# Memory keys and values in products of 512 columns, in a hybrid decoder step on eight cores

## The chip, the cores and the metric

The kernel runs on the eight cores of one Trainium2 chip. Every core does the same program on its own block of 128 prompt positions and the four tokens of one decode sequence; all cores compute keys and values of the whole prompt. The metric is the device time of the slowest core, in microseconds. A core has five engines: TensorE (PE) for products, with its loads of stationary operands (PEld), VectorE (DVE), ScalarE (ACT), GpSimd (POOL), and SyncE (SP), which issues most DMAs. Each engine goes through its own queue in order; semaphores tie the queues.

## The reference, cut to what matters

One layer of a decoder with two token mixers side by side. The input projection gives queries, keys and values for an mLSTM matrix memory (mq, mk, mv, four heads of 128) and for forgetting attention (fq, fk, fv, eight heads of 64), gates, and the input gates of the merge (mo, ga, gb). All are float32.

```python
    z = rmsnorm(x, g_mix) @ w_in
    mk = mk.reshape(bn, t, H_M, DK_M) * K_SCALE_M
    mv = mv.reshape(bn, t, H_M, DV_M)
    ...
    c_new = decay[..., None, None] * c_st + jnp.einsum('bhs,bhsd,bhse->bhde', w_s, k, v)
    ...
        logits = jnp.einsum('bthd,bshd->bhts', qb, k).astype(jnp.float32) * F_SCALE
        logits = logits + fb.transpose(0, 2, 1)[..., None] - f_keys[:, :, None, :]
```

After the merge follow a SwiGLU feed-forward (g, u, dn) and a gated embedding (pg).

## The kernel before

**Units and pieces.** `_stream` (L63) lists the work of PE as units, each an accumulation into one PSUM bank, and the weights as pieces of 512 KB that SP loads from `stream`. fk, fv, mk and mv are computed exactly by splitting: ACT casts a piece to fp32r (`wh`), DVE or POOL computes the difference (`wl`, chosen by `lo_on_vector`, L254), and a product is done three times: wh with xh, wl with xh, wh with xl. For fv, mk and mv the tokens are the stationary side, and 256 columns (two heads) of the weights are the moving side. A half (`halves`, L69) is one such set of 256 columns: two pieces of four tiles each, eight units (one for each block of 128 positions, 8 tiles x 3 products = 24 products), and a unit for the decode tokens (fvs, mvs, mks: 16 products of 256 columns with 36 stationary columns). The order is fv 0, fv 1, mv 0, mk 0, mv 1, mk 1, then mo, ga, gb and so on, which take raw pieces without a split.

**Buffers.** There are three raw slots (`NR`) and four pairs of wh and wl (`NW`). From mo on, the room of wh and wl serves as eight more raw slots (3 to 10). A split waits until the piece four splits earlier has been used (`used_wait`, L519): that is the end of that piece's last unit, its decode unit. `ends_inside` (L152) marks pieces that PE releases inside a unit (semaphore `piece_mm`); before, these are only some of dn. Three banks (`UB`) are used in turn by the units; a unit waits for the evacuation of the third unit before it.

**Order.** `_steps` (L157) writes one list of steps, STEPS, that every engine goes through, each taking the steps that concern it. Behind a unit stand first its loads and splits, then the small stages that are put there:

```python
        steps.append(("unit", n))
        steps += stream.get(n, ())
        steps += after.get(n, ())
```

`put_at(unit, 4, ...)` puts a stage between the tiles 3 and 4 of a unit. `at[p]` (L227) is the unit behind which the split of piece p is placed. The stages are: rows 0 to 9 (ten steps on DVE that make the rows of the gates; `running` is rows 6 and ends with the row `mout`, `biases` is rows 9 and sets `rows_done`); cols (PE turns the row `rr` into columns, ACT takes exponentials, DVE makes `rcolw`, by which mk is scaled); then for each of eight heads logits (PE, then DVE adds the bias `nF` and finds the maximum, then ACT takes the exponential), turn (PE transposes, ACT copies to `pT`) and values (PE, then DVE divides); cprev (PE, products of mk and mv); and behind mo the stages of the memory (mscores, mweights, mvalues).

**Behind the memory units.** `own` (L640) loads xg2 once values 7 is done. `later` (L644, L706) waits for the last decode unit: SP then loads mB and stx, and POOL issues four indirect gathers (kvg). mscores on POOL (L712) waits for mB and builds E; ACT takes the exponentials of E and mB; mweights on DVE (L1161) stands behind the evacuation of ga(0) and makes `dn`; PE asks for `dn` at mvalues 0 (L1487), behind ga(2).

Of the kernel before, what the change touches and what calls it, by code (L numbers as in the profile page):

```python
# [27 lines left out]
P = 128  # L28
# [34 lines left out]
def _stream():  # L63
# [23 lines left out]
    for half in range(2):  # L87
        halves("mv", half)
        halves("mk", half)
# [26 lines left out]
UNIT = {u[:2] if u[0] not in ("fk", "fv", "mk", "mv") else u[:3]: n for n, u in enumerate(UNITS)}  # L116
DOWN = next(n for n, p in enumerate(PIECES) if p[0] == "dn")
LATE = PIECES.index(("mo", 0))
SPLIT = [n for n, p in enumerate(PIECES) if p[0] in ("fk", "fv", "mk", "mv")]
# [11 lines left out]
KV_END = UNIT[("mks", 1)]  # L131
EARLY_END = UNIT[("mvs", 1)]
# [19 lines left out]
def ends_inside(p):  # L152

    return DOWN <= p < DOWN + NFF and (p - DOWN + 1) * 8 % NFF != 0


def _steps():  # L157
# [52 lines left out]
    stream, at = {KV_END: [("later", 0)]}, {}  # L210
# [43 lines left out]
def lo_on_vector(p):  # L254

    return ORDER[p] < 3 or p % 2 == 1


def program(nc, a, o):

    ctx = ExitStack()
    with ctx:
# [69 lines left out]
        raw += [at(f"raw{NR + n}", split_base + i * PIECE * 4, [P, PIECE]) for n, i in enumerate((0, 1, NW, NW + 1, 2, 3, NW + 2, NW + 3))]  # L332
# [76 lines left out]
        top[0] = m_base  # L409
        lff = take("lff", [HF, TW])  # L410
# [3 lines left out]
        assert top[0] <= m_base + (NB - 1) * 2 * DM * 4  # L414
# [67 lines left out]
        normx_mm, r_done = sem("normx_mm"), sem("r_done")  # L482
        gx_done, soft_done, rows_done, rows_out, mrows_in = sem("gx_done"), sem("soft_done"), sem("rows_done"), sem("rows_out"), sem("mrows_in")
# [84 lines left out]
        def _(sp):  # L568
# [1051 lines left out]
```

## Time and profile before

| | us |
|---|---|
| median of 3 runs | 507.88 (507.86 to 507.91) |
| profiled execution | 508.84 |
| its span, slowest core (core 3) | 506.7 |
| spans of all cores | 503.5 to 506.7 |
| PE busy | 499.9 (99%) |
| PEld busy | 476.2 (94%) |
| DVE, ACT, POOL busy | 187.2, 108.8, 49.3 |
| DMA moved | 86.48 MB, mean 171 GB/s |

The span runs from the first to the last instruction of a core; the time of the execution holds some 2 us more around it. Busy times of PE come from records whose ends are modelled, so that overlapping products count as one; the distance of starts tells what a product costs. The chain of waits follows the last instruction back to what released it.

### The profile page before, as it was taken

To read this page: it belongs to the slowest core of one execution; us is meant where nothing else is said; L and a number is where in the kernel's file an instruction comes from. 1 tells how busy PE (TensorE), PEld (TensorE's weight loads), DVE (VectorE), ACT (ScalarE), POOL (GpSimd) and SP (SyncE) were. 2 spreads that over 40 slices of the span, in tenths; PEclk is the share of its full clock that TensorE was granted. 3 is DMA by queue.
4 is the path that set the end of the run, shared out by engine and by line. 5 is a ranking of instruction groups with operands and counts; after the bars stand their busy time and mean duration, and the time that the engine had idled before them with its cause. 6 is when DMAs were issued, how large, how long until landed. Compare 5 with 4: busy or idle time off the path is not lost.

```text
span 506.7 us, 9294 instructions; the slowest of 8 cores (503.5 to 506.7 us)
## 1 busy us (share of the span) xinstructions
PE 499.9 (99%) x3992; PEld 476.2 (94%) x3992; DVE 187.2 (37%) x424; ACT 108.8 (21%) x169; POOL 49.3 (10%) x89
## 2 busy tenths in 40 slices
PE   7999999999999999999999999999999999999997
PEld 7999989999998888998889987999999999999997
DVE  2964426556963434423233352335221111110005
ACT  4945335112103112011110111300220000010012
POOL 2001001010101001000003300000401111111210
PEclk9899999999999999999999999999999999999999
DMA  7991302011033211312503999657999898998931
GB/s 210 318 320 55 112 37 83 1 44 41 25 94 96 84 43 41 125 43 53 198 0 102 279 331 344 194 174 228 289 337 300 292 292 294 291 295 291 294 133 44
DMA packets 26584, 86.48 MB, mean 171 GB/s; under 512 B 4496, under 2 KB 5788, under 8 KB 26544
## 3 DMA queue, kind: packets, MB, share of 16 engines
q1 hardware_dynamic: 25968, 83.78, 51.2%
q0 software_dynamic: 576, 2.11, 1.4%
q8 instruction: 32, 0.52, 0.4%
q14 instruction: 8, 0.07, 0.1%
HBM read 84.23 MB, written 1.65 MB: 169 GB/s over the span
## 4 chain that ended last, share of the span: by engine, by line
PE 97%; DMA 2%; SPq 0%; ACT 0%; DVE 0%; issue 0%; ACTq 0%
PE unit_bank L1244 42%; PE unit_bank L1297 27%; PE unit_bank L1257 7%; PE small_bank L1416 3%; PE unit_bank L1305 2%; DMA xraw<-in_xT 2%; PE logit_pair L1395 2%; PE logit_pair L1257 1%; PE turn_pair L1403 1%; PE logit_pair L1385 1%; PE logit_pair L1396 1%; PE small_bank L1426 1%; PE turn_pair L1452 1%; PE turn_pair L1244 1%; PE logit_pair L1244 1%; PE turn_pair L1257 1%
## 5 line engine op out<-in xcount | busy, mean ns | idle before, releaser
L1297 PE MATMUL unit_bank<-wh,xh 128*128 128x256 f32 (+1 forms) x384 | 110.4, 287 | 0.0
L1297 PE MATMUL unit_bank<-wh,xl 128*128 128x256 f32 (+1 forms) x384 | 108.3, 282 | 0.0
L1297 PE MATMUL unit_bank<-wl,xh 128*128 128x256 f32 (+1 forms) x384 | 108.3, 282 | 0.0
L1244 PE MATMUL unit_bank<-x5g,raw 128*128 128x132 f32 x832 | 94.1, 276 | 0.0
L1244 PEld LDWEIGHTS unit_bank<-x5g,raw 128*128 128x128 f32 x832 | 93.8, 190 | 0.0
L1297 PEld LDWEIGHTS unit_bank<-wh,xh 128*128 128x128 f32 x384 | 72.4, 189 | 0.1
L1297 PEld LDWEIGHTS unit_bank<-wl,xh 128*128 128x128 f32 x384 | 72.3, 188 | 0.0
L1297 PEld LDWEIGHTS unit_bank<-wh,xl 128*128 128x128 f32 x384 | 72.3, 188 | 0.0
L1244 PEld LDWEIGHTS unit_bank<-xg,raw 128*128 128x128 f32 x320 | 37.8, 190 | 4.9 <-issue 2.9
L1244 PE MATMUL unit_bank<-xg,raw 128*128 128x132 f32 x320 | 41.4, 282 | 0.2 <-issue 0.2
L1244 PE MATMUL unit_bank<-hid,raw 128*128 128x132 f32 x352 | 39.8, 276 | 0.0
L1244 PEld LDWEIGHTS unit_bank<-hid,raw 128*128 128x128 f32 x352 | 39.7, 190 | 0.0
L689 POOL TENSOR_TENSOR wl<-raw,wh 128x1024 fp32r<-128x1024 f32 (+1 forms) x6 | 14.5, 2410 | 185.1 <-ACT wh L756 185.1
L821 ACT ACTIVATE lg<-lg,nb 128x1024 f32<-128x1024 f32 x8 | 9.2, 1152 | 82.8 <-DVE nb L1135 82.8
L1257 PE MATMUL unit_bank<-xh,wh 128*128 128x344 f32 (+1 forms) x72 | 23.6, 330 | 2.1 <-ACT xh L781 2.0
L1257 PE MATMUL unit_bank<-xh,wl 128*128 128x344 f32 (+1 forms) x72 | 23.1, 321 | 0.0
L1054 DVE TENSOR_TENSOR xres<-unit_bank,xres 128x132 f32<-128x132 f32 x16 | 4.7, 296 | 49.0 <-PE unit_bank L1244 49.0
L756 ACT CAST wh<-raw 128x1024 fp32r<-128x1024 f32 (+2 forms) x16 | 15.9, 1040 | 29.1 <-PE unit_bank L1305 27.8
L871 ACT ACTIVATE zg<-zg 128x132 f32<-128x132 f32 x22 | 6.9, 312 | 69.2 <-DVE zg L1062 69.2
L1257 PE MATMUL unit_bank<-xl,wh 128*128 128x344 f32 (+1 forms) x72 | 20.9, 327 | 0.0
L1062 DVE TENSOR_TENSOR zg<-unit_bank,rB 128x132 f32<-128x132 f32 x22 | 6.5, 295 | 33.3 <-PE unit_bank L1244 33.3
L1062 DVE TENSOR_TENSOR zu<-unit_bank,rB 128x132 f32<-128x132 f32 x22 | 6.5, 295 | 33.1 <-PE unit_bank L1244 33.1
(310 smaller groups left out, 668.0 us busy)
## 6 DMA issues: line engine op xcount, KB each, us to landing
raw<-in_stream SPq DMA_DIRECT2D x125, 512.0 KB, 5.5
xraw<-in_xT SPq DMA_DIRECT2D x8, 514.0 KB, 12.7
oraw<-in_stream SPq DMA_DIRECT2D x8, 512.0 KB, 9.2
nF<-scratch_fb SPq DMA_DIRECT2D x8, 512.0 KB, 3.8
raw<-in_w_fg SPq DMA_DIRECT2D x2, 544.0 KB, 6.1
mB<-scratch_mrows SPq DMA_DIRECT2D x1, 792.0 KB
xg<-in_x_own SPq DMA_DIRECT2D x1, 528.0 KB, 3.4
xres<-in_x_own SPq DMA_DIRECT2D x1, 528.0 KB, 16.1
```

Source lines behind the costliest of these rows:

```text
L689: nc.gpsimd.tensor_tensor(wl[ORDER[p] % NW][:, 0:w], raw[slot(p)][:, 0:w], wh[ORDER[p] % NW][:, 0:w].bitcast(F32), ALU.subtract).then_inc( ...
L756: nc.scalar.copy(wh[ORDER[p] % NW][:, lo:w], raw[slot(p)][:, lo:w]).then_inc(w_hi, 1)
L821: nc.scalar.activation(lg[:], lg[:], ACT.Exp, bias=nb[:, i % 2:i % 2 + 1]).then_inc(exp_done, 1)
L871: nc.scalar.activation(zg[:, c % 2], zg[:, c % 2], ACT.Silu).then_inc(silu_done, 1)
L1062: nc.vector.tensor_tensor((zg if what == "g" else zu)[:, c % 2], cols, rB5[:], ALU.mult).then_inc(unit_out, 1)
L1244: ins = nc.tensor.matmul(bank(n)[:, 0:TO], whole(p)[:, first:first + P], x[:, k], start=k == 0, stop=k == len(tiles) - 1)
L1257: ins = nc.tensor.matmul(bank(n)[:, 0:hi - lo], s, m[:, k, lo:hi], start=k == 0 and j == 0, stop=k == KC - 1 and j == 2)
L1297: ins = nc.tensor.matmul(bank(n)[:, 0:w], s, m[:, cols], start=k == 0 and j == 0, stop=k == KC - 1 and j == 2)
L1305: ins = nc.tensor.matmul(bank(n)[0:SW, 0:w], x_dec[:, k], m[:, cols], start=k == 0 and j == 0, stop=k == KC - 1 and j == 1)
L1385: ins = nc.tensor.matmul(out, blk[:], squares, start=True, stop=True)
L1395: nc.tensor.matmul(L0[:], q, kT[rows, i // 2, 0:512], start=True, stop=True)
L1416: ins = nc.tensor.matmul(SB[:, 0:P], V[:, j, i // 2].rearrange("p s d -> p (s d)")[:, first:first + P], pT[:, j * P:(j + 1) * P], start=j ...
```

## The change

mv and mk of one half become one kind, mb: keys and values of two heads stand side by side in 512 columns, in four quarter pieces of two tiles each (`memory`). A unit is 8 tiles x 3 products of 512 columns, there are eight units and one decode unit (mbs) for each half, and the decode units of fv and mb stand two places earlier, behind the sixth unit. A unit is evacuated by two DVE instructions, keys and values. Quarters 0 to 2 of mb, and the first piece of fv's half 1, are released inside the last unit (`piece_mm`), and their successors' splits are placed one unit earlier than the release, except for quarter 2 of half 1. The stages are placed at every half of a wide unit: the even ones between tiles 3 and 4, the odd ones behind it; cprev 0 stands behind mb(0,7). rows 6 signals `rr_done`, and cols waits for that in place of `rows_done`. The evacuation of mb(0,0) is held until cols has made `rcolw`. The slots 3 to 10 for mo 3, ga 0 and so on are loaded as the last unit, mb(1,7), releases the quarters, in place of the end of mvs and mks; slots 0 to 2 as the differences that read them are done. The scaling of xg2 (`scale`) moves into mb(1,7). In the cut diff lines with only "..." stand for what is left out.

```diff
-        UNITS.append((kind + "s", half, 0, pair))
+            if i == NB - 3:
+                UNITS.append((kind + "s", half, 0, pair))
+
+    def memory(half):
+        four = list(range(len(PIECES), len(PIECES) + 4))
+        PIECES.extend([("mb", half, q) for q in range(4)])
+        for i in range(NB):
+            UNITS.append(("mb", half, i, four))
+            if i == NB - 3:
+                UNITS.append(("mbs", half, 0, four))
...
-        halves("mv", half)
-        halves("mk", half)
+        memory(half)
...
 def ends_inside(p):
 
+    if PIECES[p][0] == "mb":
+        return PIECES[p][2] < 3
+    if PIECES[p][:2] == ("fv", 1):
+        return PIECES[p][2] == 0
     return DOWN <= p < DOWN + NFF and (p - DOWN + 1) * 8 % NFF != 0
+
+
+def late_user(p):
+
+    if slot(p) < NR:
+        return max(i for i in SPLIT if ORDER[i] % NR == slot(p))
+    return SPLIT[-NW + (slot(p) - NR) // 2]
...
-    for n, unit in enumerate([("fv", 1, i) for i in (1, 3, 4, 5, 6, 7)] + [("mv", 0, i) for i in (0, 1, 2, 3)]):
+    for n, unit in enumerate([("fv", 1, i) for i in (1, 2, 3, 4, 5, 6)]):
         put(unit, ("rows", n))
-    put(("mv", 0, 4), ("cols", 0))
+    put_at(("mb", 0, 0), 4, ("rows", 6))
+    put(("mb", 0, 0), ("rows", 7))
+    put_at(("mb", 0, 1), 4, ("cols", 0), ("held", UNIT["mb", 0, 0]))
+    put(("mb", 0, 1), ("rows", 8))
+    put_at(("mb", 0, 2), 4, ("rows", 9))
     stages = [(s, g) for g in range(HF) for s in ("logits", "turn", "values")]
-    slots = [(kind, half, i) for half in range(2) for kind in ("mv", "mk") for i in range(NB)]
     for n, stage in enumerate(stages):
-        put(slots[n + (7 if n >= 13 else 6)], stage)
-    put(slots[-1], ("own", 0))
-    put(("mv", 1, 0), ("cprev", 0))
+        at_slot = n + 6
+        unit = ("mb", at_slot // 16, at_slot % 16 // 2)
+        if at_slot % 2:
+            put(unit, stage)
+        else:
+            put_at(unit, 4, stage)
+    put_at(("mb", 1, NB - 1), 4, ("scale", 0))
+    put(("mb", 0, NB - 1), ("cprev", 0))
...
-            free = -1 if p < LATE else (EARLY_END if slot(p) < NR + 4 else KV_END)
+            free = -1 if p < LATE else at[late_user(p)] if slot(p) < NR else LAST_UNIT[late_user(p)] - ends_inside(late_user(p))
...
-                at[p] = max(reached, LAST_UNIT[SPLIT[ORDER[p] - NW]], at[SPLIT[ORDER[p] - 1]])
+                old = SPLIT[ORDER[p] - NW]
+                at[p] = max(reached, LAST_UNIT[old] - (ends_inside(old) and PIECES[p][1:] != (1, 2)), at[SPLIT[ORDER[p] - 1]])
...
 def lo_on_vector(p):
 
+    if PIECES[p][0] == "mb":
+        return PIECES[p][2] % 2 == 1 - PIECES[p][1]
...
-                        sp.wait_ge(unit_mm, (EARLY_END if slot(p) < NR + 4 else KV_END) + 1)
+                        if slot(p) < NR:
+                            lo_wait(sp, late_user(p))
+                        else:
+                            used_wait(sp, late_user(p))
...
-                own.step(nc.vector.tensor_scalar(mout[:], mrows[:, 2, P - 1::DS], -1.0, None, ALU.mult))
+                nc.vector.tensor_scalar(mout[:], mrows[:, 2, P - 1::DS], -1.0, None, ALU.mult).then_inc(rr_done, 1)
...
+                    keys, values = (ps[:, j * 256:(j + 1) * 256].rearrange("p (h d) -> p h d", h=2) for j in range(2))
+                    if r == NB - 1:
+                        nc.vector.tensor_scalar(mko[:, 2 * c:2 * c + 2], keys, rcolk[:, r:r + 1], None, ALU.mult)
+                    else:
+                        nc.vector.tensor_tensor(mk[:, r], keys, rcolw[:, r, 2 * c:2 * c + 2].unsqueeze(2).to_broadcast([P, 2, DM]), ALU.mult)
                     dst = mvo[:, 2 * c:2 * c + 2, 0:DM] if r == NB - 1 else mv[:, r, :, 0:DM]
-                    nc.vector.tensor_scalar(dst, heads, rcol[:, r:r + 1], None, ALU.mult).then_inc(unit_out, 1)
-                elif what in ("fvs", "mks", "mvs"):
-                    dst = {"fvs": tok_s[:, 256 * c:256 * c + 256], "mks": mk_s[:, 2 * c:2 * c + 2, :], "mvs": mv_s[:, 2 * c:2 * c + 2, 0:DM]}[what]
+                    nc.vector.tensor_scalar(dst, values, rcol[:, r:r + 1], None, ALU.mult).then_inc(unit_out, 1)
...
-                elif kind == "unit":
+                elif kind == "held" or kind == "unit" and i != UNIT["mb", 0, 0]:
                     evac(i)
...
+            def wide_unit(n, upto=None):
+
+                _what, _c, r, pieces = UNITS[n]
+                begin, end = done_tiles.get(n, 0), upto or KC
+                done_tiles[n] = end
+                for k in range(begin, end):
+                    hi, lo = piece(pieces[k // 2])
+                    cols = slice(k % 2 * 512, (k % 2 + 1) * 512)
+                    xs = [b[:, k, r * P:(r + 1) * P] for b in (xh, xl)]
+                    for j, (s, m) in enumerate(((xs[0], hi), (xs[0], lo), (xs[1], hi))):
+                        ins = nc.tensor.matmul(bank(n)[:, 0:512], s, m[:, cols], start=k == 0 and j == 0, stop=k == KC - 1 and j == 2)
+                    if r == NB - 1 and k in (1, 3, 5):
+                        ins.then_inc(piece_mm, 1)
+                if end == KC:
+                    ins.then_inc(unit_mm, 1)
...
+                        if c == 1 and r == NB - 1 and k == 3:
+                            ins.then_inc(piece_mm, 1)
...
-                    pe.wait_ge(rows_done, 1)
+                    pe.wait_ge(rr_done, 1)
...
-                    out_wait(pe, "mks", i)
+                    out_wait(pe, "mb", i, NB - 2)
...
```

In STEPS the part around the change of halves then reads, in order: tiles 0 to 3 of mb(0,6), logits 2, the rest of mb(0,6), split of quarter 0 and of quarter 1 of half 1, load of its quarter 3, turn 2, tiles 0 to 3 of mb(0,7), values 2, the rest of mb(0,7), split of quarters 2 and 3, loads of mo 0 to 2, logits 3, cprev 0. The part at the end reads: mb(1,6), own, loads of mo 3 and ga 0 to 4, values 7, tiles 0 to 3 of mb(1,7), scale, the rest, later, loads of ga 5 and 6, mo(0).

## Rows read from the trace of the kernel before

**Rows 1.** Page, part 1: busy us (share of span) and instructions of each engine.
```profile
PE 499.9 (99%) x3992; PEld 476.2 (94%) x3992; DVE 187.2 (37%) x424; ACT 108.8 (21%) x169; POOL 49.3 (10%) x89
```

**Rows 2.** Chain of waits in time order: start us, us, engine, tile, line, count.
```profile
65.64 7.55 PE unit_bank L1257 x48
...
131.28 1.87 PE unit_bank L1305 x16
...
173.96 0.90 PE turn_pair L1403 x8
174.86 2.84 PE unit_bank L1297 x24
177.70 1.78 PE small_bank L1416 x16
...
273.85 2.04 PE unit_bank L1244 x16
...
284.75 7.40 PE unit_bank L1244 x64
292.15 0.89 PE turn_pair L1490 x4
```

**Rows 3.** Timeline of PE, normx: start us, us, engine, line, operation, out<-in, count.
```profile
38.23 0.40 PE L1334 MATMUL turn_pair<-sum_lo,ones 128*128 128x512 f32 x1
38.47 0.40 PE L1333 MATMUL small_bank<-sum_hi,ones 128*128 128x512 f32 x1
...
38.94 0.17 PE L1333 MATMUL turn_pair<-sum_hi,ones 128*128 128x4 f32 x1
```

**Rows 4.** Timelines of ACT, POOL, DVE at splits; in brackets idle before, releaser.
```profile
200.27 1.98 ACT L756 CAST wh<-raw 128x1024 fp32r<-128x1024 f32 x2
203.32 1.01 ACT L826 COPY pT<-turn_pair 128x1024 f32<-128x1024 f32 x1 [1.08 <-PE turn_pair L1403]
...
201.37 2.38 POOL L689 TENSOR_TENSOR wl<-raw,wh 128x1024 fp32r<-128x1024 f32 x1 [36.21 <-ACT wh L756]
...
202.27 2.56 DVE L1082 TENSOR_TENSOR wl<-raw,wh 128x1024 fp32r<-128x1024 f32 x1 [1.42 <-ACT wh L756]
```

**Rows 5.** Timeline of SP's issues, loads of mo 3 and ga 0 to 2.
```profile
237.74 2.10 SPq L595 DMA_DIRECT2D raw<-in_stream  x4
```

**Rows 6.** Timelines of POOL, ACT, DVE from the gathers to dn, 272 to 312 us.
```profile
273.98 1.11 POOL L710 DMA_INDIRECT kvg<-in_cache,gather  x1 [70.22 <-PE unit_bank L1305]
...
279.86 1.27 POOL L716 TENSOR_TENSOR E<-mB,maskT 128x512 f32<-128x512 f32 x1 [1.15 <-DMA mB<-scratch_mrows]
...
283.48 1.07 ACT L838 ACTIVATE mB<-mB 128x1056 f32<-128x1056 f32 x1
...
288.80 0.70 DVE L1163 TENSOR_TENSOR qs<-zq,mB 128x528 f32<-128x528 f32 x1
...
291.50 0.16 DVE L1173 TENSOR_TENSOR dn<-dn,sw_s 4x16 f32<-4x16 f32 x1
```

**Rows 7.** DMA queues in 241:246, 274:280, 280:288: packets, MB, share (q0 gathers).
```profile
q1 hardware_dynamic: 506, 1.86, 97.9%
...
q1 hardware_dynamic: 238, 1.00, 56.2%
...
q1 hardware_dynamic: 329, 1.12, 49.9%
q0 software_dynamic: 287, 1.09, 47.1%
```

**Rows 8.** Timeline of DVE, first and last of the nine instructions of `running`.
```profile
138.40 0.67 DVE L954 TENSOR_SCALAR rr<-rr,mxz 4x896 f32<-4x896 f32 x1
...
141.17 0.16 DVE L962 TENSOR_SCALAR mout<-mrows 4x2 f32<-4x2 f32 x1
```

**Rows 9.** Groups of PE by shape: count | busy us, mean ns of one | idle.
```profile
L1297 PE MATMUL unit_bank<-wh,xh 128*128 128x256 f32 x320 | 91.7, 287 | 0.0
...
L1305 PE MATMUL unit_bank<-wh,x_dec 128*36 128x256 f32 x40 | 9.8, 284 | 0.0
```

More of the change, by code:

```diff
@@ L115 @@
 _stream()
-UNIT = {u[:2] if u[0] not in ("fk", "fv", "mk", "mv") else u[:3]: n for n, u in enumerate(UNITS)}
+UNIT = {u[:2] if u[0] not in ("fk", "fv", "mb") else u[:3]: n for n, u in enumerate(UNITS)}
 DOWN = next(n for n, p in enumerate(PIECES) if p[0] == "dn")
 LATE = PIECES.index(("mo", 0))
-SPLIT = [n for n, p in enumerate(PIECES) if p[0] in ("fk", "fv", "mk", "mv")]
+SPLIT = [n for n, p in enumerate(PIECES) if p[0] in ("fk", "fv", "mb")]
 ORDER = {p: i for i, p in enumerate(SPLIT)}
@@ L130 @@
 OUT_ORDER = [n for i in range(PARTS) for n in (i, PARTS + i)] + list(range(2 * PARTS, len(UNITS)))
-KV_END = UNIT[("mks", 1)]
-EARLY_END = UNIT[("mvs", 1)]
+KV_END = UNIT[("mb", 1, NB - 1)]
 FK = [PIECES.index(("fk", 0, part)) for part in range(2)]
@@ L208, in _steps @@
     put(("pg", 1), ("sum6", 0))
-    stream, at = {KV_END: [("later", 0)]}, {}
+    stream, at = {KV_END: [("later", 0)], KV_END - 1: [("own", 0)]}, {}
     reached = -1
@@ L408, in program @@
         assert v_end >= xraw_end
-        top[0] = m_base
-        lff = take("lff", [HF, TW])
+        mv_base = v_end - (NB - 1) * 2 * (DM + 1) * 4
+        top[0] = m_base + 4 * 2 * DM * 4
         cm = take("cm", [HM, TO])
@@ L413, in program @@
         lf_own = take("lf_own", [HF, TO])
-        assert top[0] <= m_base + (NB - 1) * 2 * DM * 4
+        assert top[0] <= mv_base
+        top[0] = mv_base + 3 * 2 * (DM + 1) * 4
+        lff = take("lff", [HF, TW])
+        assert top[0] <= v_end
         top[0] = v_base
@@ L482, in program @@
         normx_mm, r_done = sem("normx_mm"), sem("r_done")
+        rr_done = sem("rr_done")
         gx_done, soft_done, rows_done, rows_out, mrows_in = sem("gx_done"), sem("soft_done"), sem("rows_done"), sem("rows_out"), sem("mrows_in")
@@ L706, in _ @@
                 elif kind == "later":
-                    unit_wait(pool, "mks", 1)
+                    unit_wait(pool, "mb", 1, NB - 1)
                     pool.wait_ge(idx_done, 1)
@@ L1008, in evac @@
                                             ALU.mult).then_inc(unit_out, 1)
-                elif what == "mk":
+                elif what == "mb":
                     if c == 0 and r == 0:
+                        nc.vector.memset(mv_s[:, :, DM:], 1.0)
+                    if c == 0 and r == 3:
                         dve.wait_ge(rows_out, 48)
-                    heads = ps[:, 0:256].rearrange("p (h d) -> p h d", h=2)
-                    if r == NB - 1:
-                        nc.vector.tensor_scalar(mko[:, 2 * c:2 * c + 2], heads, rcolk[:, r:r + 1], None, ALU.mult).then_inc(unit_out, 1)
-                    else:
-                        nc.vector.tensor_tensor(mk[:, r], heads, rcolw[:, r, 2 * c:2 * c + 2].unsqueeze(2).to_broadcast([P, 2, DM]), ALU.mult).then_inc(unit_out, 1)
-                elif what == "mv":
-                    if c == 0 and r == 0:
-                        nc.vector.memset(mv[:, :, :, DM:], 1.0)
-                        nc.vector.memset(mv_s[:, :, DM:], 1.0)
                     if c == 0 and r == NB - 1:
@@ L1096, in _ @@
                     rows(i)
-                elif kind == "own":
+                elif kind == "scale":
                     dve.wait_ge(own2_in, 16)
@@ L1289, in unit @@
                     own_unit(n, [(pieces[0], k * P) for k in range(KC)], xg if n < START else xg2, upto=upto)
-                elif what in ("fv", "mk", "mv"):
+                elif what == "mb":
+                    wide_unit(n, upto)
+                elif what == "mbs":
+                    pe.wait_ge(x_dec_done, 1)
+                    for k in range(KC):
+                        for j, m in enumerate(piece(pieces[k // 2])):
+                            ins = nc.tensor.matmul(bank(n)[0:SW, 0:512], x_dec[:, k], m[:, k % 2 * 512:(k % 2 + 1) * 512], start=k == 0 and j == 0, stop=k == KC - 1 and j == 1)
+                    ins.then_inc(unit_mm, 1)
+                elif what == "fv":
                     w = 256 + (GATES if (what, c) == ("fv", 0) else 0)
@@ L1297, in unit @@
                             ins = nc.tensor.matmul(bank(n)[:, 0:w], s, m[:, cols], start=k == 0 and j == 0, stop=k == KC - 1 and j == 2)
+                        if c == 1 and r == NB - 1 and k == 3:
+                            ins.then_inc(piece_mm, 1)
                     ins.then_inc(unit_mm, 1)
-                elif what in ("fvs", "mks", "mvs"):
+                elif what == "fvs":
                     pe.wait_ge(x_dec_done, 1)
@@ L1545, in piece @@
     def piece(kind, c, part=0):
-        if kind in ("fk", "fv", "mk", "mv"):
+        if kind == "mb":
+            both = _np.concatenate([w_in[part * 256:(part + 1) * 256, OFF[m] + 256 * c:OFF[m] + 256 * (c + 1)] for m in ("mk", "mv")], 1)
+            return both.reshape(2, P, 512).transpose(1, 0, 2).reshape(P, D)
+        if kind in ("fk", "fv"):
             lo = OFF[kind] + 256 * c
```

27 lines of the change are left out of this document (18 added, 9 removed).

## The prediction, made before the changed kernel was run

> **What bounds the kernel now.** I read the page first: TensorE (PE) is busy 99% of the span [rows 1], and no other engine comes near. Then the chain of waits in order of time: from the first product to the end it stays on PE, piece behind piece. In the part that is changed a unit of 24 products of 256 columns takes 2.84 us, 118.3 ns a product, and the next stage follows without a hole [rows 2]. So a change there counts by what it takes off PE's own queue and by any wait that it puts into it. For the waits I then read the timelines of ScalarE (ACT), VectorE (DVE), GpSimd (POOL) and of the DMA queue where the pieces are prepared, and the DMA view of the stage behind the memory units.
>
> **The products.** 32 units of 24 products (mv and mk, two halves, 8 blocks) become 16 units of 24: 768 products of 256 columns become 384 of 512. The trace has 512-column products of the same type, each with its own stationary load, in `normx`: three spacings between 38.23 and 38.94 make 0.71 us, 237 ns each [rows 3]. By the trend of the width, 344 columns take 7.55/48 = 157.3 ns [rows 2], which is 0.443 ns a column over 256, and 512 would take 118.3 + 256 x 0.443 = 232 ns. A pair of the old ones takes 236.6. The gain is between -0.4 and 4.9 ns a pair, -0.2 to 1.9 us in all; I take 234.5 ns, between the two, so 2.1 x 384 = 0.8 us. The four decode units of 16 products at 1.87 us [rows 2] become two of 16 at 16 x 0.2345 = 3.75: 7.48 against 7.50, nothing.
>
> **The quarter pieces at the change of halves.** A wide unit needs all four buffers of wh and wl, so the four quarters of half 1 can only replace those of half 0 inside the last unit of half 0, mb(0,7), as `wide_unit` releases them after tiles 1, 3 and 5. `_steps` appends behind each unit first `stream` and then `after`, and `at[p]` puts the splits of the quarters 0 and 1 behind the unit before, mb(0,6). ACT's queue there reads: cast of quarter 0, cast of quarter 1, copy of pT for turn 2. PE's reads: turn 2, tiles 0 to 3 of mb(0,7), values 2, tiles 4 to 7. The cast of quarter 1 waits for the end of tile 3. Values 2 waits for the copy of pT, which is queued behind that cast. So PE comes to values 2 at the very moment that ACT may begin the cast. Two casts took 1.98 us and the copy of pT took 1.01 [rows 4]; PE stands for 0.99 + 1.01 and three hand-overs, for which I allow 0.2 us as an estimate: **2.2 us** (2.0 to 2.4). Before, the casts stood behind the decode unit and the copy had a whole unit of cover. It is not below nothing: nothing else in PE's queue can run in that time. Queued on ACT behind it is only the rest of the same chain; DVE waits for the cast of quarter 0 and has no other due work.
>
> **The loads behind the memory units.** Before, mo 3 and ga 0 to 2 were loaded at the end of the mvs unit of half 1 (issue at 237.74 [rows 5]), long ahead. Now mo 3 and ga 0 to 4 (slots 3 to 8, the wh and wl buffers) can only be loaded as mb(1,7) releases the quarters, and SP issues them ahead of mB, which `later` issues behind the unit. So six loads of 0.524 MB, 3.15 MB in all, now stand in one queue ahead of mB. Let V be the end of values 7 and M the start of mo(0): M = V + 24 x 0.2345 = V + 5.6.
> What mB may take: before, M was 273.85 [rows 2]; POOL could use mB at 279.86, the exponentials of mB ended at 284.55, DVE worked on the weights from 288.80 to 291.66 [rows 6], and PE asked for them (mvalues 0) at 292.15 = M + 18.3 [rows 2]. From mB to the last exponential lie 4.69 us, in DVE 2.86, so mB may come as late as M + 18.3 - 4.69 - 2.86 = M + 10.75 at no cost.
> When it comes: the four loads issued at 237.74 moved 1.86 of their 2.10 MB between 241 and 246 [rows 7], so the bulk began some 3 us after the issue and ran at 0.372 MB/us. The first of the six is released after tile 1, issued at V + 1.6, and moves from V + 4.6. Alone, the six take 8.5 us and mB's 0.81 MB 2.2: V + 15.3 = M + 9.7, in time by 1.0. But `later` also starts POOL's four gathers of the cache. Before, the first was issued at 273.98; until 280 no packet of that queue moved, and from 280 to 288 it took 47.1% against 49.9% of SP's queue, which moved 1.12 MB in 8 us, 0.14 MB/us [rows 6, 7]. Now they would begin at V + 11.9. By then SP has moved 7.3 x 0.372 = 2.72 MB, 1.24 are left, and at 0.14 they take 8.9 us: mB at V + 20.8 = M + 15.2, and PE stands 4.4 us at mvalues 0. Bounds: 0 and 4.4. I take **2.8 us**, nearer to the shared end, since that sharing is measured between these two queues, but below it, since the start after 3 us is the slowest that this trace has for such a load. Everything behind mvalues 0 moves with PE; there is no later slack on PE to give it back.
>
> **Edits at nothing, with their cover.** *Quarters 2 and 3 of half 0.* The first half of fv(1,7) ends some 131.8; ACT casts quarter 2 in 1.0, POOL takes 2.4 for its difference [rows 4], to about 135.3. PE asks for it 12 products into mb(0,0), at 133.15 + 2.8 = 136.0. DVE's difference of quarter 3 comes about 1.1 behind POOL's end, as a DVE difference did that met POOL's (204.83 against 203.75) [rows 4], so at 136.5, and PE asks at 137.4. Cover 0.7 and 0.9; what is later than that is paid once. *The held evacuation.* `running` took 2.93 us [rows 8]; behind the difference it ends near 139.5, and PE asks for it (`rr_done`) 36 products into the wide units, at 141.6: 2 us to spare. The held evacuation follows at about 144, while PE needs its bank at mb(0,3), near 150.6. Behind it on DVE wait only the evacuation of mb(0,1) and the last rows. *Wide evacuations* are the same two DVE instructions per block, now in a row, and a unit of 5.6 us covers them. *The stages* (logits, turn, values) keep their number; a half unit between them is 2.81 us where a unit was 2.84, worth at most 8 x 0.03 = 0.2 us if an exponential ends last there. *mo 3 and ga 0 to 2 themselves* land some 9 us ahead of their units, the first of which is asked for at 284.75 = M + 10.9 [rows 2]. *The decode units moved two places up* change no length.
>
> **Sum.** -0.8 + 2.2 + 2.8 = +4.2 us. The profiled execution took 508.84, so 513.0 for one like it; the median of the three runs shown is 507.88, 0.96 lower, and on it the forecast is **512.1 us**.
>
> **The rivals.**
> *Only the first wait.* The gathers stay behind what SP has queued: before, their first packet also came just as mB and its neighbour were through [rows 7]. Then mB comes at M + 9.7 and costs nothing: -0.8 + 2.2 = +1.4, **509.3**. Against it: the queues shared evenly as soon as both moved.
> *Faster: the stationary loads set the spacing.* If a product of 256 columns is spaced by its stationary load (PEld is busy 94% [rows 1]) and not by its columns, then half the loads free PE, and 512 columns at the granted full clock of 2.4 GHz take 213 ns. Then 23.3 ns x 384 = 8.9 us are gained, and with both waits it is -3.9: **504.0**. It is faster by over 1 us as soon as a product is under 236.6 - 6.0/0.384 = 221 ns. Against it: the decode products have a stationary side of 36 columns and take 1.87/16 = 117 ns all the same [rows 2, 9], and the 512-column rows show 237 [rows 3]. The Trainium skill, "TensorE: Matmul & The Clock Gate", section "Back-to-back issue gap", speaks in this direction: in a stream of stationary loads and products it states about 131 ns for a product of 512 columns, by which the change would gain 384 x 105.6 = 40 us; the rows at 237 ns differ from it, and the sum goes by the rows.
> *Neither wait.* ACT or the queue isn't held as I read it, and only the narrow gain stays: -0.8, **507.1** (-1.9 to +0.2).
> *Only the second wait:* -0.8 + 2.8 = +2.0, **509.9**.
> *More waits.* Both at their upper ends and the covers of 0.7 and 0.9 us gone: 0.2 + 2.4 + 4.4 + up to 1, about +7.5, **515.4**.
>
> **How the numbers follow.** Chances: the forecast 0.58, only the first wait 0.17, faster by the spacing 0.06, neither wait 0.07, only the second 0.06, more waits 0.06. A measurement of this kernel can tell about 0.2%, 1.0 us, from no change. Faster by more than that: the spacing and a third of "neither", 0.08. Within it: the rest of "neither" and the lower edge of "only the first wait", 0.09. Slower: 0.83. The range from 509.0 to 514.6 takes in the forecast with the bounds of its second wait, and both cases of one wait; it leaves out the spacing, neither wait and the worst, 0.19.
>
> **What would show it.** Products: starts of the 512-column products 232 to 237 ns apart. First wait: a hole of about 2 us on PE ahead of values 2, ended by ACT's copy of pT, with both casts just ahead of it on ACT. Second: POOL's E waiting for mB until M + 12 or later, and PE idle ahead of mvalues 0. The forecast is wrong if PE's records run through at values 2, or if mB lands by M + 10.

## The result, and the profile after

The changed kernel takes 524.39 us in the median of 4 runs (521.34 to 525.34), the kernel before 507.87 (507.09 to 507.91). The ratio is 1.0316, with a 95% interval from 1.029 to 1.0343: 16.5 us slower, where 512.1 was forecast with a range from 509.0 to 514.6. The profiled execution took 523.86. Four of the experiments' runs fell on chips where the kernel before took 540 to 545 us as well, at granted clocks of 0.92 to 0.95; of those only the waits are used.

The page of the changed kernel: its span and part 1, to be laid beside [rows 1].

```profile
span 521.7 us, 8462 instructions; the slowest of 8 cores (516.0 to 521.7 us)
...
PE 500.8 (96%) x3576; PEld 453.4 (87%) x3576; DVE 182.9 (35%) x430; ACT 109.0 (21%) x169; POOL 50.3 (10%) x89
```

PE is busy for about as long as before, but in a span 15 us longer: it stands. Two places make nearly all of it, and the clock behind the second adds the rest. The first is values 2, at the change of halves; timelines of PE and of ACT on core 4 (the slowest): start, duration, engine, line, operation, and in brackets the idle time and its releaser.

```profile
189.84 0.40 PE L1331 MATMUL unit_bank<-wh,xh 128*128 128x512 f32 x1
190.08 0.40 PE L1331 MATMUL unit_bank<-wl,xh 128*128 128x512 f32 x1
190.32 0.39 PE L1331 MATMUL unit_bank<-wh,xl 128*128 128x512 f32 x1
192.81 2.05 PE L1484 MATMUL small_bank<-pT,V 128*128 128x128 f32 x16 [2.10 <-ACT pT L862]
...
189.40 1.05 ACT L792 CAST wh<-raw 128x1024 fp32r<-128x1024 f32 x1 [2.63 <-PE unit_bank L1331]
190.80 1.05 ACT L792 CAST wh<-raw 128x1024 fp32r<-128x1024 f32 x1 [0.35 <-PE unit_bank L1331]
191.75 1.01 ACT L862 COPY pT<-turn_pair 128x1024 f32<-128x1024 f32 x1
```

The two casts stand ahead of the copy, the second cast begins only after tile 3, and values 2 follows the copy. From 190.32 to 192.81 are 2.49 us where a product takes 0.23: 2.26 us lost, on all eight cores alike. Before, values followed turn and unit without a hole [rows 2].

The second place is mvalues 0. Timelines of core 4 again, of SP, POOL, ACT, DVE and PE in that order; they answer to [rows 5] and [rows 6].

```profile
267.95 0.33 SPq L679 DMA_DIRECT2D xg<-in_x_own  x1
269.30 4.54 SPq L631 DMA_DIRECT2D raw<-in_stream  x6
273.90 0.69 SPq L683 DMA_DIRECT2D mB<-scratch_mrows  x1
...
273.75 1.12 POOL L746 DMA_INDIRECT kvg<-in_cache,gather  x1 [71.83 <-PE unit_bank L1331]
...
294.74 1.26 POOL L752 TENSOR_TENSOR E<-mB,maskT 128x512 f32<-128x512 f32 x1 [16.14 <-DMA mB<-scratch_mrows]
...
298.35 1.06 ACT L874 ACTIVATE mB<-mB 128x1056 f32<-128x1056 f32 x1
...
302.37 0.15 DVE L1215 TENSOR_TENSOR dn<-dn,sw_s 4x16 f32<-4x16 f32 x1
...
273.30 1.96 PE L1286 MATMUL unit_bank<-xg,raw 128*128 128x132 f32 x16
...
284.06 7.47 PE L1286 MATMUL unit_bank<-xg,raw 128*128 128x132 f32 x64
302.58 1.69 PE L1558 MATMUL turn_pair<-dn,ones 128*128 128x264 f32 x3 [11.06 <-DVE dn L1215]
```

mo(0) starts at 273.30 (M). PE is through with its units 18.2 us later, at 291.5, as before. But mB, issued at 273.90, reaches POOL only at 294.74 = M + 21.4, and PE waits for `dn` for 11.1 us; on the eight cores the wait is 8.0 to 11.1 us. The DMA queues of core 4 between 269 and 279 and between 279 and 294.7 us (packets, MB, share of the 16 engines; q1 is SP's, q0 the gathers'), to be laid beside [rows 7]:

```profile
q1 hardware_dynamic: 679, 2.53, 81.1%
...
q0 software_dynamic: 3, 0.01, 0.4%
...
q1 hardware_dynamic: 658, 2.44, 52.7%
q0 software_dynamic: 557, 2.05, 45.4%
```

Until 279 SP's queue has the engines for itself. From then on the gathers take nearly half, and SP moves 0.155 MB/us. The near-even shares, 52.7% and 45.4%, agree with the Trainium skill, "DMA: Bandwidth & Descriptors", section "Queues, rings and completion order": each DMA engine goes round between the queues that have work, packet by packet.

The third cost is behind the hole. First the windows of core 4 (busy time of PE, PEld, DVE, ACT, POOL, then PE's granted clock, DMA share, GB/s), then three pieces of its chain of waits.

```profile
280.00:291.40 11.40, 11.40 (x106) 10.99 (x104) 1.36 (x5) 0.58 (x1) 0.00 (x0) 1.00 0.98 282
...
294.80:302.40 7.60, 0.00 (x0) 0.00 (x0) 2.92 (x7) 1.71 (x3) 5.08 (x6) 0.50 1.01 359
302.60:311.80 9.20, 9.20 (x35) 8.31 (x36) 1.74 (x5) 0.67 (x2) 0.00 (x0) 0.50 0.79 267
312.00:320.00 8.00, 8.00 (x59) 6.59 (x59) 5.86 (x8) 0.64 (x1) 0.00 (x0) 1.00 0.35 119
```

```profile
304.71 1.76 PE unit_bank L1286 x8
...
308.36 1.97 PE unit_bank L1286 x8
...
316.24 1.00 PE unit_bank L1286 x8
```

While PE stands, its granted clock falls to 0.50, that is 1.2 GHz, and on core 4 stays there for 9 us after PE runs again: eight products take 1.97 us where they take 1.00 at 2.4 GHz. It fell in this hole on all eight cores, and on the other seven lasted 3.2 to 5.0 us beyond it. Behind the hole at values 2 it fell on three (1, 6 and 7), for about 3 us.

**The account** of the slowest core, core 4 after (521.7) against core 3 before (506.7), is cut at the first transpose of the gates, which starts at 111.3 after and at 112.9 before, and at mvalues 0. The changed kernel's core is there 1.6 us earlier. From there until PE asks for mvalues 0 are 180.24 us against 179.11: +1.13, the 2.26 of the first hole less what the products gave. The second hole is +11.06. From mvalues 0 to the end are 219.14 against 214.75: +4.39, and half of the 9.2 us at half clock is 4.6. The sum is the 15.0 between the spans.

### The profile page after: what moved, and what is told of

Its sections match the earlier page's. It is cut to its first block and busy times, and to the rows that moved or that the text cites. A ratio compares the mean times of both kernels' runs of the same rounds, so it can differ in the third digit from the quotient of the medians.

```text
span 521.7 us, 8462 instructions; the slowest of 8 cores (516.0 to 521.7 us)
## 1 busy us (share of the span) xinstructions
PE 500.8 (96%) x3576; PEld 453.4 (87%) x3576; DVE 182.9 (35%) x430; ACT 109.0 (21%) x169; POOL 50.3 (10%) x89
## 5 line engine op out<-in xcount | busy, mean ns | idle before, releaser
L1331 PE MATMUL unit_bank<-wh,xh 128*128 128x512 f32 x128 | 52.6, 411 | 0.0
L1331 PE MATMUL unit_bank<-wl,xh 128*128 128x512 f32 x128 | 50.7, 396 | 0.0
L1331 PE MATMUL unit_bank<-wh,xl 128*128 128x512 f32 x128 | 50.4, 394 | 0.0
L1286 PEld LDWEIGHTS unit_bank<-xg,raw 128*128 128x128 f32 x320 | 39.7, 198 | 4.7 <-issue 2.5
L1363 PE MATMUL unit_bank<-wh,xh 128*128 128x272 f32 (+1 forms) x128 | 36.8, 287 | 0.0
L1363 PE MATMUL unit_bank<-wh,xl 128*128 128x272 f32 (+1 forms) x128 | 36.5, 285 | 0.0
L1363 PE MATMUL unit_bank<-wl,xh 128*128 128x272 f32 (+1 forms) x128 | 36.4, 285 | 0.0
L1331 PEld LDWEIGHTS unit_bank<-wh,xl 128*128 128x128 f32 x128 | 24.2, 189 | 5.7
L1331 PEld LDWEIGHTS unit_bank<-wh,xh 128*128 128x128 f32 x128 | 24.2, 189 | 4.8
L1331 PEld LDWEIGHTS unit_bank<-wl,xh 128*128 128x128 f32 x128 | 24.1, 189 | 4.6
L1363 PEld LDWEIGHTS unit_bank<-wh,xh 128*128 128x128 f32 x128 | 24.2, 189 | 0.1
L1363 PEld LDWEIGHTS unit_bank<-wl,xh 128*128 128x128 f32 x128 | 24.1, 188 | 0.0
L1363 PEld LDWEIGHTS unit_bank<-wh,xl 128*128 128x128 f32 x128 | 24.1, 188 | 0.0
```

The costliest lines, as they stand in the source:

```text
L1286: ins = nc.tensor.matmul(bank(n)[:, 0:TO], whole(p)[:, first:first + P], x[:, k], start=k == 0, stop=k == len(tiles) - 1)
L1331: ins = nc.tensor.matmul(bank(n)[:, 0:512], s, m[:, cols], start=k == 0 and j == 0, stop=k == KC - 1 and j == 2)
L1363: ins = nc.tensor.matmul(bank(n)[:, 0:w], s, m[:, cols], start=k == 0 and j == 0, stop=k == KC - 1 and j == 2)
```

## The experiments

**Take the first wait away.** Behind mb(0,6) the stages come ahead of the splits, so that ACT copies pT for turn 2 before the two casts; nothing else changes.

```diff
-        steps += stream.get(n, ())
-        steps += after.get(n, ())
+        parts = [stream.get(n, ()), after.get(n, ())]
+        for part in parts[::-1] if n == UNIT["mb", 0, NB - 2] else parts:
+            steps += part
```

> Behind mb(0,6) the stage turn 2 stands ahead of the splits of quarters 0 and 1, so ACT copies pT before it casts; all else as in the changed kernel. Queue theory: the hole of 2.5 us ahead of values 2 goes, and with it the stretch at half clock that some cores show after it: 521.5 to 522.3, with the long hole at mvalues 0 as before. Rival (the hole comes from the release of the quarters or from the transposes, not from the copy's place): the hole stays and the time is 524.4 within 1 us.

Measured: 522.24 us (521.69 to 523.08), 1.0259 [1.0208, 1.031] of the kernel before. The hole at values 2 is gone on every core. What is left of the waits on its slowest core (5), from the list of PE's waits between 60 and 480 us (total, times, longest):

```profile
PE turn_pair L1559 <- DVE dn L1216: 10.3, 1, 10.3
```

So ACT's order alone made the first hole, and the second does not depend on it.

**Take the second wait away.** Of the six loads only mo 3 and ga 0 stay ahead of mB; ga 1 to 4 are issued behind it, as the last unit ends.

```diff
-            free = -1 if p < LATE else at[late_user(p)] if slot(p) < NR else LAST_UNIT[late_user(p)] - ends_inside(late_user(p))
+            free = -1 if p < LATE else at[late_user(p)] if slot(p) < NR else LAST_UNIT[late_user(p)] - (ends_inside(late_user(p)) and slot(p) < NR + 2)
```

> Only mo 3 and ga 0 stay ahead of mB; ga 1 to ga 4 are issued behind mB and stx; all else as in the changed kernel. Place theory (mB is late because six loads stand ahead of it in SP's queue and four gathers share the rate): E on POOL starts by M + 7, the hole at mvalues 0 and the stretch at half clock behind it are gone, 524.4 - 11 - 4.5 = 509 within 1 us. Rival (the stage has too many bytes, whatever their order): the hole moves to ga 1 to ga 4, whose pieces now come late, 514 to 520. Second rival (half clock comes with the wide products and not with the hole): the hole goes, the half clock stays, about 513.

Measured: 513.95 us, 1.0096 [1.0065, 1.0128]. Timeline of POOL on core 1, then a window of core 0 behind the first hole:

```profile
284.39 1.26 POOL L752 TENSOR_TENSOR E<-mB,maskT 128x512 f32<-128x512 f32 x1 [3.27 <-DMA mB<-scratch_mrows]
```

```profile
195.00:198.60 3.60, 3.60 (x15) 3.12 (x14) 1.24 (x2) 0.00 (x0) 0.34 (x1) 0.53 0.15 60
```

E comes in time, PE runs through at mvalues 0, and the half clock behind it is gone too. So that clock was the hole's doing. The time is 5 us above the expected 509; the kernel before took 1.1 us more on this chip than where 509 was worked out, and the traces show three further costs. On five of eight cores the clock now fell behind the first hole (core 0: 0.53 in the second row), which adds 1.6 us: from the transposes of the gates to values 7 these take 157.9 us, the other three 156.3. The loads moved behind mB make holes of their own on five cores, 0.6 to 1.8 us in all. And six cores ran for over 3 us at half clock behind a wait for `xh` at the start of the span, where one did in the kernel before and none in the changed one; this edit does not touch that place.

**Take both away.**

> Both edits together. Place and queue theories: no hole is left, and what stays of the change is the gain of the products, 0.8 to 1.3 us: 506.6 to 507.1, so 0.2% under the kernel before. Bytes rival: 512 or more. If the two holes were all but a wide unit gains nothing: 507.9.

Measured: 509.57 us, 1.0009 [0.9987, 1.0032]: the kernel before, within what can be told. The expected 0.2% under it did not come; where it went is taken up below. On the same chip the first wait, put back, costs 513.95 - 509.57 = 4.4 us, and the second 522.24 - 509.57 = 12.7. Each is more than its hole (2.26; 7.4 to 10.4 in that run), in part by what the clock then takes. No core has the hole at values 2 or at mvalues 0 any more; the largest that remain, on the cores 6 and 5:

```profile
PE unit_bank L1287 <- DMA raw<-in_stream: 1.6, 2, 1.1
...
PE unit_bank L1287 <- issue: 1.2, 1, 1.2
```

**The products alone.** As the last, but each product of 512 columns is issued as two of 256, each with its own stationary load.

```diff
-                        ins = nc.tensor.matmul(bank(n)[:, 0:512], s, m[:, cols], start=k == 0 and j == 0, stop=k == KC - 1 and j == 2)
+                        for side in range(2):
+                            half = slice(cols.start + side * 256, cols.start + (side + 1) * 256)
+                            ins = nc.tensor.matmul(bank(n)[:, side * 256:(side + 1) * 256], s, m[:, half], start=k == 0 and j == 0 and side == 0, stop=k == KC - 1 and j == 2 and side == 1)
```

> As the kernel with both edits, but each product of 512 columns is issued as two of 256, so 384 products more, each with its own stationary load; order, pieces and evacuations are the same. By columns (118.3 ns against 234.5 a pair of them): 0.8 us more than the kernel with both edits, 0.8 to 1.3 with what the trace of the changed kernel shows. Rival (the stationary load sets the spacing): 8.9 us more. Rival (width is worth nothing): the same within 0.3 us.

Measured: 511.18 us, 1.0038 [1.0014, 1.0062]; 1.6 us above the run before. Timelines of PE on core 6 from a transpose of the gates to values 7, first with 512 columns, then with two times 256:

```profile
113.07 0.21 PE L1436 MATMUL turn_pair<-ident,gt_s 4*96 4x4 f32 x1
...
264.39 1.95 PE L1485 MATMUL small_bank<-pT,V 128*128 128x128 f32 x16
```

```profile
113.66 0.20 PE L1438 MATMUL turn_pair<-ident,gt_s 4*96 4x4 f32 x1
...
266.10 1.95 PE L1487 MATMUL small_bank<-pT,V 128*128 128x128 f32 x16
```

151.32 us against 152.44: the width is worth 1.1 us over the 15 units in between, 3.1 ns a pair (1.1 to 1.5 us on all eight cores). Neither 8.9 us nor nothing.

**What delays mB: its own queue or the gathers?** The changed kernel, with POOL's gathers moved behind its work on E; the six loads stay ahead of mB.

```diff
-                elif kind == "later":
-                    unit_wait(pool, "mb", 1, NB - 1)
-                    ...
                 elif kind == "mscores":
                     ...
+                    unit_wait(pool, "mb", 1, NB - 1)
+                    pool.wait_ge(idx_done, 1)
+                    for j in range(PAGES):
+                        pool.indirect_dma_start(...)
```

> As the changed kernel, but POOL issues the four gathers of the cache only behind its work on E, so mB has the transfers to itself and the six loads. This tells the loads ahead of mB from the sharing with the gathers. Sharing theory: the six loads alone take mB to M + 10 or 11, so the hole at mvalues 0 shrinks from 11 us to under 1.5 and the half clock there goes; the gathers now end late and PE waits for them at the page's transposes in ga 5, by 0 to 5 us: 510 to 515. Rival (six loads ahead are enough by themselves): E starts at M + 17 or later and the hole stays over 6 us.

Measured: 521.5 us, 1.0274 [1.0254, 1.0294]. The hole at mvalues 0 shrinks to 4.4 us or less, and is gone on core 2. Waits of PE on core 0, then its timeline of POOL:

```profile
PE small_bank L1509 <- DMA kvg<-in_cache,gather: 4.4, 1, 4.4
PE turn_pair L1557 <- DVE dn L1214: 2.5, 1, 2.5
```

```profile
294.20 1.12 POOL L754 DMA_INDIRECT kvg<-in_cache,gather  x1 [0.67 <-POOL E_s L749]
```

E starts 11.3 to 15.0 us after the start of mo(0), where it started 18.4 to 21.4 us after it with the gathers. So the gathers made most of the hole (8.0 to 11.1 us with them), and the six loads alone the rest. But the gathers now come too late for the page transposes in ga 5, which wait 2.4 to 4.8 us on seven cores, and the clock falls behind that hole instead (core 0: 0.50 from 311.2 to 317.8): the time missed the expected 510 to 515, and what happened lies between the two theories.

**Towards a version that beats both.** Both waits taken away, and POOL's gathers wait for mo(0), so that they share with fewer of the loads.

```diff
-                    unit_wait(pool, "mb", 1, NB - 1)
+                    unit_wait(pool, "mo", 0)
```

> As the kernel with both edits (copy of pT ahead of the casts; ga 1 to ga 4 behind mB), but POOL issues the gathers behind mo(0) in place of mb(1,7), 2 us later, so that mB, ga 1 and ga 2 are through before the gathers take their share. Place theory: the waits of about 1.3 us for ga 2 or ga 3, which some cores showed with both edits, go: about 1 us less than that kernel and 0.3 to 0.5% under the kernel before on the same chip. Rival (the stage has too many bytes): the wait moves to ga 4, ga 5 or the transposes of the pages, no faster than with both edits.

Measured: 508.65 us, 1.0006 [0.9993, 1.0019]. The waits for ga 2 and ga 3 are gone, as the place theory had it; its 0.3 to 0.5% under the kernel before is not. Six cores run without a hole from 60 us on; the two that started late stand at mo(0). Timelines of core 2, one of these, from the issue of xg2 to mo(0), then of core 0:

```profile
267.30 0.33 SPq L680 DMA_DIRECT2D xg<-in_x_own  x1
...
272.56 1.26 DVE L1142 TENSOR_TENSOR xg<-xg,gcol 128x1056 f32<-128x1056 f32 x1 [4.03 <-DMA xg<-in_x_own]
...
273.92 2.04 PE L1287 MATMUL unit_bank<-xg,raw 128*128 128x132 f32 x16 [1.12 <-issue]
...
265.45 0.33 SPq L680 DMA_DIRECT2D xg<-in_x_own  x1
...
268.79 1.26 DVE L1142 TENSOR_TENSOR xg<-xg,gcol 128x1056 f32<-128x1056 f32 x1 [2.10 <-DMA xg<-in_x_own]
```

xg2 takes 5.3 us on the late core and 3.3 on the early one. The next kernel tests one reason, the large loads beside it: SP waits until xg2 has landed before it issues the loads of mo 3 and ga 0, and the gathers wait for mo(1).

```diff
                     sp.dma_start(xg2[:], a["x_own"]).then_inc(own2_in, 16)
+                    sp.wait_ge(own2_in, 16)
...
-                    unit_wait(pool, "mo", 0)
+                    unit_wait(pool, "mo", 1)
```

> Both holes are mended as in the run before it, and in addition SP waits until xg2 has landed before it issues the loads of mo 3 and ga 0 to 4, and POOL's gathers wait for mo(1) in place of mo(0), 2 us later. In the run without this the late cores (2 and 4) stood 1.5 to 1.6 us at mo(0), xg2 taking 5.3 us from its issue to its scaling where the early cores took 3.4, while the early cores ended about 1.3 us ahead of the kernel before. Theory A: the late core's xg2 is slowed by the loads that the other cores already run. Then the hole at mo(0) is gone on every core, the slowest core is about 1.3 us ahead of the kernel before, and the time is 0.2 to 0.3% under it (506.3 to 506.8 where the kernel before takes 507.7). Theory B: xg2 is slow on a late core for another reason, or the loads, which start 2 us later, now come too late: ga 3 landed only 0.4 us ahead of its use before, so a hole of about 1.5 us stands at ga 3 or the hole stays at mo(0), and the time is within 0.2% of the kernel before.

> The kernel of the run before this one again (xg2 landed before SP issues the loads of mo 3 and ga 0 to 4, gathers behind mo(1)), on another chip: on the first all executions, those of the kernel before too, took 540 us, at granted clocks of 0.93 to 0.95. Theory A, the late core's xg2 is slowed by the loads that the other cores already run: no hole at mo(0) on any core, the slowest core about 1.3 us ahead of the kernel before, time 0.2 to 0.3% under it. Theory B, xg2 is slow for another reason or the cost moves to the loads, which start 2 us later: a hole of about 1.5 us at mo(0) or at ga 2 or ga 3, time within 0.2% of the kernel before.

> Both holes mended, SP waiting for xg2 before the loads of mo 3 and ga 0 to 4, gathers behind mo(1): the same kernel as in the two runs on the chip that took 540 us for every kernel, for a chip that takes about 508 us for the kernel before. Theory A, the late core's xg2 is slowed by the loads that the other cores already run: no hole at mo(0) on any core, the slowest core about 1.3 us ahead of the kernel before, time 0.2 to 0.3% under it. Theory B, xg2 is slow for another reason or the cost moves to the loads, which start 2 us later: a hole of about 1.5 us at mo(0) or at ga 2 or ga 3, time within 0.2% of the kernel before.

Measured: 540.56 us (540.45 for the kernel before) and 540.62 (540.22) on the first chip, then 508.99, 1.0006 [0.998, 1.0031], on another. There core 4, one of the late ones, and POOL of core 0:

```profile
267.00 0.33 SPq L680 DMA_DIRECT2D xg<-in_x_own  x1
...
270.68 1.26 DVE L1143 TENSOR_TENSOR xg<-xg,gcol 128x1056 f32<-128x1056 f32 x1 [2.43 <-DMA xg<-in_x_own]
```

```profile
282.25 0.94 POOL L748 DMA_INDIRECT kvg<-in_cache,gather  x1 [0.30 <-issue]
283.21 1.27 POOL L754 TENSOR_TENSOR E<-mB,maskT 128x512 f32<-128x512 f32 x1
```

xg2 takes 3.7 us on the late core, and no core stands at mo(0); the time expected by the first theory, 0.2 to 0.3% under the kernel before, did not come. That the other cores' loads had slowed xg2 is not shown. The edit holds back a core's own loads too, and on core 2 of the kernel before this one SP's queue had moved 0.98 MB by 273, more than the 0.54 of xg2, so its own loads were moving among the last packets. And in the changed kernel, which holds nothing back, xg2 took 3.7 us on the latest core as well. In place of that hole every core stands 1.6 to 1.7 us at mvalues 0, since POOL issues all four gathers ahead of E. With the gathers behind E instead, on the chip with 540 us:

> The same kernel, but POOL issues the gathers behind its work on E, some 4 us later still. Theory A of the run beside it gives the same time less what ga 3 still cost there: 506.3 to 506.8 where the kernel before takes 507.7, with ga 2 to ga 4 landing 1 us or more earlier than in the run beside it. Theory B, the cost moves on: the gathers, issued about 9 us behind the start of mo(0) and shared with SP's loads, land after the 28.4 us at which ga 5 is broken for the page transposes, and PE stands 1 to 5 us there, as it did (2.7 to 5.0 us) when only the gathers were put behind E; the time is then 508 to 512.

Measured: 544.41 us (540.45 for the kernel before), with waits of 1.1 to 2.3 us for the gathers at the page transposes on seven cores; the cost moved on, as its second theory had it. PE also still stands 0.6 to 1.8 us at mvalues 0 on every core, though E now starts 7.4 to 8.8 us after mo(0): on six cores one of DVE's steps towards `dn` (`dn<-qs,stx`) took 1.0 to 1.3 us where it takes 0.15 in the last kernel. Why is not shown. The last kernel issues two gathers behind mo(0), then E, then the other two.

> In the run before, with xg2 landed ahead of the loads and the gathers behind mo(1), no core stood at mo(0) any more and ga 1 to ga 4 landed some 2.7 us ahead of their use, but POOL issued the gathers from 6.5 to 11.4 us after the start of mo(0) and came to E only then, and PE stood 1.6 to 1.7 us at mvalues 0 on every core. Here POOL issues two gathers behind mo(0), then makes E, then issues the other two. Theory A, only POOL's order made that hole: E starts at 5 to 7 us after the start of mo(0), PE runs through at mvalues 0, nothing else comes in its place, and the time is 0.15 to 0.3% under the kernel before (506.6 to 507.0 where that takes 507.7). Theory B, the wait moves on: the two early gathers share with SP's loads and a hole of 1 to 2 us stands at ga 2 or ga 3, or the two late ones make one at the page transposes in ga 5; the time is then within 0.2% of the kernel before, as it was in the run before.

> The kernel of the run before again (two gathers behind mo(0), E, then the other two), for a chip that takes about 508 us for the kernel before: the first took 545 us for both kernels, at granted clocks of 0.92 to 0.94, and PE had no hole at mo(0), ga 2, ga 3 or the page transposes there. Theory A: no hole on PE, time 0.15 to 0.3% under the kernel before. Theory B: a hole of 1 to 2 us at mvalues 0, ga 2, ga 3 or ga 5, time within 0.2% of it.

Measured: 544.91 us against 545.0 on one chip, and 509.27, 1.0026 [1.0009, 1.0043], on another. On the latter five cores have no hole from 60 us on, and four of these end at 503.1 to 503.4, below every core of the kernel before (503.5 to 506.7). The fifth, core 2, ends at 505.3, with 2.5 us of waiting for its first `xh` and then over 3 us at half clock. The other three end at 505.3 to 506.9 with waits, the largest on core 7 ahead of ga 1:

```profile
288.49 3.85 PE L1291 MATMUL unit_bank<-xg,raw 128*128 128x132 f32 x32 [1.45 <-DMA raw<-in_stream]
```

So no version here beats the kernel before; the mended ones lie within 0.3% of it, the last one measurably above.

**Where the 1.3 us of the products go in the mended kernels** is part answer, part open. The part that is shown: some cores lose more than that at their start, before any of the small holes above. In the kernel whose gathers wait for mo(0), the cores 2 and 4 stand 3.6 and 3.5 us for the first `xh`, the other six at most 1.8, and behind that wait their clock falls. Window of core 2 (columns as above):

```profile
11.80:15.00 3.20, 3.20 (x13) 3.20 (x12) 2.42 (x3) 3.20 (x6) 0.00 (x0) 0.50 0.95 314
```

The clocks listed for every execution say the same. In the ten executions of that kernel under 510 us, 34 of 80 cores have a mean granted clock under 0.9975, about what one such stretch takes from it; of the kernel before on that chip, 4 of 128. These 34 took 505.4 us on average, and the slowest core was one of them each time. The other 46 took 503.4, where such cores took 504.4 before. So the gain of about 1 us is there on a core whose clock holds, and the time is that of a core whose clock does not. Where in the span it fell is known for the profiled execution alone.

The open part: why more cores start late. ACT's first `xh` starts at 7.0 to 7.8 us on the eight cores of the kernel before, at 7.2 to 9.2 with the change, and at 7.8 to 9.2 in the last kernel. Timelines of ACT, on the latest core of the kernel before, then of the changed one:

```profile
7.80 0.58 ACT L778 ACTIVATE xh<-xraw,gcol 128x344 fp32r<-128x344 f32 x1 [2.27 <-DMA xraw<-in_xT]
```

```profile
9.22 0.58 ACT L814 ACTIVATE xh<-xraw,gcol 128x344 fp32r<-128x344 f32 x1 [2.18 <-DMA xraw<-in_xT]
```

The first loads are issued at the same times (0.76, 1.20 and 1.66 us, within 0.01), but the data move later. The diff does not touch them, and no experiment was made on it; it rests on one profiled execution of each kernel.

## Why the prediction was wrong, by its own steps

**What bounds the kernel: right.** It is PE's queue, and both waits that the prediction named came where it put them, ended by the instructions that it named.

**The products: right in sign, small in size.** 234.5 ns was taken and 0.8 us gained; the starts are 233 ns apart, which is 3.3 ns on each of 384 pairs, 1.27 us, inside the bounds (-0.2 to 1.9). The trend of the width (232) was the better of the two sources, the three spacings of `normx` (237) [rows 3] the worse. The rival in which the stationary loads set the spacing falls with the run of the products alone. The Trainium skill, "TensorE: Matmul & The Clock Gate", section "Back-to-back issue gap", states about 131 ns for a product of 512 columns in a stream of stationary loads and products; the trace differs from it, with 233 ns.

**The first wait: right as a hole, 2.26 us for 2.2.** Its price was more, 4.4 us in the runs with and without it once the second wait was gone: on five of eight cores the clock fell behind it, which adds 1.6 us, and more cores lost clock at the start. Beside the second wait it was about 3 us, by the ratios 1.0316 and 1.0259, whose intervals overlap.

**The second wait: the step that failed.** The prediction wrote that SP would have moved 2.72 MB when the gathers begin, that 1.24 would be left, and put mB at M + 15.2 with a hole of at most 4.4 us, of which it took 2.8. Its times were good: V was 267.6, M 273.3 = V + 5.7 (5.6 forecast), the gathers began at 279.0 (279.5), the shared rate was 0.155 MB/us (0.14). The term that was mis-sized is the amount moved by then. SP's queue of core 4 from 272 to 279 us:

```profile
q1 hardware_dynamic: 537, 1.99, 90.4%
```

The loads began at 272, on time (V + 4.6), but ran at 0.29 MB/us (1.99 MB in 7 us) and not at the 0.372 of [rows 7]. So 1.96 MB were left, which at 0.155 take 12.6 us; and as the queue moved 2.44 before E could start, some packets of the loads behind mB will have moved ahead of its last ones: 15.7 us in place of 8.9. The loads alone were mis-sized too: with the gathers out of the way E started at M + 11.3 to M + 15.0, where the prediction had mB at M + 9.7 and no wait. The bound of 4.4 was no bound, since it took the best rate of the trace for every byte moved before the gathers and ended with mB's own bytes, and the value was then taken below it. Why the rate was lower is open.

**The clock: left out.** The sum counted holes at their length. Behind the long one PE ran at 1.2 GHz for 9 us on core 4, +4.4 us. The term stood at nothing, without a reason. The trace of before held a warning that the prediction did not read: on core 3, behind the 2.0 us that PE stands for `xh` at its start, the windows show this (columns as above):

```profile
13.80:17.00 3.20, 3.20 (x13) 3.20 (x12) 2.81 (x4) 3.20 (x6) 0.00 (x0) 0.50 1.00 317
```

**The covers held.** No hole at the quarters 2 and 3, none at the held evacuation or the columns. mo 3 and ga 0 to 2 landed in time in the changed kernel itself; in the mended ones their margin became the next bound.

**The sum:** -0.8 + 2.2 + 2.8 = +4.2 forecast; -1.3 + 2.3 + 11.1 + 4.4 = +16.5 in its parts on core 4, of which 1.6 do not show between the spans, as core 3 of the kernel before had lost them at its start. "More waits", the worst rival at 515.4, was too small for the same reason.

## What to carry to other kernels

When loads are moved to where a buffer is released, list everything that is queued behind them on the same DMA queue, and count what other queues start at that moment: a small load that an engine needs soon (mB) belongs ahead of large ones that are needed late. Bound the landing of a transfer by the slowest rate that any row shows, not by the best, and leave room for the packets of what is queued behind it. On an engine that is hardly ever idle, price a hole like these (2 us and more) not at its length alone but with the stretch at half clock that may follow it. And read the slowest core by itself: here a core that waited for its first data and then lost its clock hid a gain that the others showed.

## What was not expected of the hardware

Behind the 2.49-us spacing at values 2 the granted clock fell to 1.2 GHz on three of eight cores in one run and on five in another; behind holes of 8 us and more it fell on all. A core that reached the issue of xg2 1.8 us later than another got its 528 KB in 5.3 us in place of 3.3, and a late core got them in 3.7 when every core held its large loads back until its own xg2 was there; the cause is not shown. With the same first issues, SP's queues had moved 0.04 to 0.21 MB after 4.5 us in the changed kernel, where it was 0.29 to 0.44 before; that is not explained.
